# Second block: the norm behind the mixer's update from three means; first block: each sum of squares as two products

### What is the reference?

```python
# first block, per layer
x = x + 0.5 * _swiglu(_rms_norm(x, ffn1_norm[l]), ffn1_w_gu[l], ffn1_w_down[l])
x = x + _hybrid_mixer(_rms_norm(x, mix_norm[l]), w_in[l], ...)
x = x + 0.5 * _swiglu(_rms_norm(x, ffn2_norm[l]), ffn2_w_gu[l], ffn2_w_down[l])

# second block, per layer
h = _rmsnorm(x, pre_mix_norm[l])
h = _hybrid_mixer_2(h, cos, sin, w_in[l], ...)
x = x + _rmsnorm(h, post_mix_norm[l])
h = _rmsnorm(x, pre_ffn_norm[l])
h = _conv_glu_ffn(h, ffn_up[l], ffn_conv[l], ffn_conv_bias[l], ffn_down[l])
x = x + _rmsnorm(h, post_ffn_norm[l])
```

### What does the change do?

In the first block, GpSimd adds only seven of the eight squares; TensorE takes two products for the mean, one of `ssum` and one of the eighth square (`sqb[:, 1]`), both accumulated in one bank. The first sum of the program is likewise left in two parts.

In the second block, the mean of squares of the new `x` is not taken from the new `x`. With r the reciprocal root of the first norm and p = `hm` * post gain, it is r * r * mean(p * p) + 2 * r * mean(p * x) + mean(x * x). ScalarE squares `hm` and p, VectorE makes p * x, the sums of the first six chunks are made in trees (GpSimd for the squares, VectorE for p * x), and TensorE takes three means of three products each. mean(x * x) is kept in `ssum` from the norm at the start of the layer. VectorE combines the means in five operations, and threads the update of `x` between the normed chunks. GpSimd's lines that follow, the addition of odd chunks and the odd low parts, are unchanged.

```diff
         def mean_square(at, k, by_token=False):
-            pe.wait_ge(summed.sem, summed.upto(at, 7 * (k + 1) if at[0] == 2 else 7 * k))
+            pe.wait_ge(summed.sem, summed.upto(at, 6 * k))
+            pe.wait_ge(squared.sem, squared.upto(at, KC * k))
+            parts = (ssum[:], sqb[:, 1])
...
-            pe.matmul(ps[:, AUX, 0:T], ones_d[:], ssum[:], start=True, stop=True).then_inc(mean_sq.sem, 1)
+            pe.matmul(ps[:, AUX, 0:T], ones_d[:], parts[0], start=True, stop=False)
+            pe.matmul(ps[:, AUX, 0:T], ones_d[:], parts[1], start=False, stop=True).then_inc(mean_sq.sem, 1)
...
-            mean_square(at, 0)
-            mean_square_direct(at, 1)
+            def mean_of(part, chunk, run, out):
+                pe.wait_ge(run.sem, run.upto(at, 4))
+                pe.matmul(out, ones_d[:], part[:, 0], start=True, stop=False)
+                for c in (KC - 2, KC - 1):
+                    pe.wait_ge(chunk.sem, chunk.upto(at, c + 1))
+                    last = pe.matmul(out, ones_d[:], part[:, c], start=False, stop=c == KC - 1)
+                return last
+
+            mean_of(sq_out, out_sq, out_sq_run, ps[:, AUX, 0:T]).then_inc(mean_sq.sem, 1)
+            mean_of(x_post, cross, cross_run, ps[:, AUX + 1, T:2 * T])
+            mean_of(sq_post, post_sq, post_sq_run, ps[:, AUX + 1, 0:T]).then_inc(mean_sq.sem, 1)
...
-                square(at, 0, 2 * j, hm[:, 2 * j])
-                square(at, 0, 2 * j + 1, hm[:, 2 * j + 1])
-            root(at, 1)
+            act.activation(warm[:, 0:1], eps[:, 0:1], ACT.Sqrt)
+            for c in range(KC):
+                if c == 2:
                     split(at, so.slot0 + 2 + LEAD, 0, SLOT)
+                act.wait_ge(x_new.sem, x_new.upto(at, c + 1))
+                act.activation(sq_out[:, c], hm[:, c], ACT.Square).then_inc(out_sq.sem, 1)
+                act.activation(sq_post[:, c], hm[:, c], ACT.Square, scale=gains2[:, 4 * layer + 1, c:c + 1])\
+                   .then_inc(post_sq.sem, 1)
+            root(at, 1, T, False)
             split(at, so.slot0 + 3 + LEAD, 0, SLOT)
-            for c in range(KC):
-                x_ready(act, at, 0, c)
-                act.activation(sq8[:, c], x[:, c], ACT.Square).then_inc(squared.sem, 1)
-            root(at, 2)
+            act.wait_ge(next_mean.sem, next_mean.upto(at, 5))
+            act.activation(rms[:, 0:T], sqb[:, 0], ACT.Sqrt).then_inc(rooted.sem, 1)
...
                     inverse(at, 0)
+                    if layer:
+                        dve.tensor_tensor(ssum[:], rms[:, 0:T], rms[:, 0:T], ALU.mult).then_inc(x_mean.sem, 2)
...
+            def cross_of(c):
+                dve.wait_ge(x_new.sem, x_new.upto(at, c + 1))
+                dve.scalar_tensor_tensor(x_post[:, c], hm[:, c], gains2[:, 4 * layer + 1, c:c + 1], x[:, c],
+                                         ALU.mult, ALU.mult).then_inc(cross.sem, 1)
...
+            for c in range(KC):
+                if c == 2:
+                    cross_of(1)
+                    cross_add(1, 2, 0, 1)
                     split(at, so.slot0 + 2 + LEAD, 0, SLOT)
+                tile_done(dve, at, so, c // 2, c % 2)
+                dve.tensor_copy(hm[:, c], out_tile(c)).then_inc(x_new.sem, 1)
+                if c == 1:
+                    cross_of(0)
+                if 3 <= c < KC - 1:
+                    cross_of(c - 1)
+                if c == KC - 2:
+                    cross_add(2, 6, slice(2, 4), slice(4, 6))
+                    cross_add(3, 6, 2, 3)
+                    cross_of(c)
+            cross_of(KC - 1)
+            cross_add(4, 6, 0, 2)
+
+            def x_after_mix():
+                inverse(at, 1)
+                def add_post(c):
+                    dve.scalar_tensor_tensor(v[:, c], hm[:, c], gains2[:, 4 * layer + 1, c:c + 1], rstd[:, 0:T],
+                                             ALU.mult, ALU.mult).then_inc(post_v.sem, 1)
+                    if c % 2 == 0:
+                        dve.wait_ge(post_v.sem, post_v.upto(at, c + 1))
+                        dve.tensor_tensor(x[:, c], x[:, c], v[:, c], ALU.add).then_inc(x_new.sem, 1)
+                def normed(c):
+                    x_ready(dve, at, 0, c)
+                    dve.scalar_tensor_tensor(v[:, c], x[:, c], gains2[:, 4 * layer + 2, c:c + 1], sqb[:, 1],
+                                             ALU.mult, ALU.mult).then_inc(v_ok.sem, 1)
+                nm = sqb[:, 0]
+                dve.wait_ge(mean_sq.sem, mean_sq.upto(at, 3))
+                dve.tensor_tensor(nm, ps[:, AUX + 1, 0:T], rstd[:, 0:T], ALU.mult).then_inc(next_mean.sem, 1)
...
+                dve.tensor_scalar(nm, nm, EPS, None, ALU.max).then_inc(next_mean.sem, 1)
+                add_post(0)
+                add_post(1)
+                dve.wait_ge(rooted.sem, rooted.upto(at, 3))
+                dve.reciprocal(sqb[:, 1], rms[:, 0:T]).then_inc(rstd_ok.sem, 1)
+                dve.wait_ge(rstd_ok.sem, rstd_ok.upto(at, 3))
+                normed(0)
+                add_post(2)
+                for c in range(1, KC):
+                    normed(c)
+                    if c < KC - 2:
+                        add_post(c + 2)
+                    if c % 2:
+                        low_even(at, 0, c - 1)
...
-            post(1)
+            x_after_mix()
             split(at, so.slot0 + 3 + LEAD, 0, SLOT)
-            inverse(at, 2)
-            for c in range(KC):
-                dve.scalar_tensor_tensor(v[:, c], x[:, c], gains2[:, 4 * layer + 2, c:c + 1], rstd[:, 0:T],
-                                         ALU.mult, ALU.mult).then_inc(v_ok.sem, 1)
-                if c >= 2 and c % 2 == 0:
-                    low_even(at, 0, c - 2)
-            low_even(at, 0, KC - 2)
...
-            for c in range(1, KC):
+            for c in range(1, KC - 1):
                 add_square(at, k, c)
...
-            add_squares(at, 0)
+            part_add(sq_out, out_sq, out_sq_run, 1, 2, 0, 1)
+            part_add(sq_post, post_sq, post_sq_run, 1, 2, 0, 1)
+            for part, chunk, run in ((sq_out, out_sq, out_sq_run), (sq_post, post_sq, post_sq_run)):
+                part_add(part, chunk, run, 2, 6, slice(2, 4), slice(4, 6))
+                part_add(part, chunk, run, 3, 6, 2, 3)
+                part_add(part, chunk, run, 4, 6, 0, 2)
             add_odd(at, 0)
             for c in range(1, KC, 2):
                 low(at, 0, c)
```

More of the change, by code:

```diff
@@ L286, in program @@
     sq8 = at_byte("sq8", [KC, T], area + 67 * KB)
+    sq_out = at_byte("sq_out", [KC, T], area + 24 * KB)
+    sq_post = at_byte("sq_post", [KC, T], area + 32 * KB)
+    x_post = at_byte("x_post", [KC, T], area)
     hm = at_byte("hm", [KC, T], area + 44 * KB)
@@ L334, in program @@
     x_odd = sig("x_odd", 0, KC)
+    out_sq = sig("out_sq", 0, KC)
+    post_sq = sig("post_sq", 0, KC)
+    cross = sig("cross", 0, KC)
+    out_sq_run = sig("out_sq_run", 0, 4)
+    post_sq_run = sig("post_sq_run", 0, 4)
+    cross_run = sig("cross_run", 0, 4)
+    x_mean = sig("x_mean", 0, 2)
+    next_mean = sig("next_mean", 0, 5)
     projected = sig("projected", 20, 8)
-    squared = sig("squared", 3 * KC, 4 * KC, pre=KC, mid=KC)
-    summed = sig("summed", 21, 7, pre=7)
+    squared = sig("squared", 3 * KC, 2 * KC, pre=KC, mid=KC)
+    summed = sig("summed", 18, 0, pre=6)
     first_sum = sig("first_sum", 0, 0)
@@ L554, in mean_square @@
         def mean_square(at, k, by_token=False):
-            pe.wait_ge(summed.sem, summed.upto(at, 7 * (k + 1) if at[0] == 2 else 7 * k))
+            pe.wait_ge(summed.sem, summed.upto(at, 6 * k))
+            pe.wait_ge(squared.sem, squared.upto(at, KC * k))
+            parts = (ssum[:], sqb[:, 1])
             if by_token:
                 for t in range(NT):
-                    pe.matmul(ps[:, AUX, T + t:T + t + 1], ssum[:, t * P:(t + 1) * P], ones_d[:, 0:1],
-                              start=True, stop=True)
-            pe.matmul(ps[:, AUX, 0:T], ones_d[:], ssum[:], start=True, stop=True).then_inc(mean_sq.sem, 1)
+                    for part in parts:
+                        pe.matmul(ps[:, AUX, T + t:T + t + 1], part[:, t * P:(t + 1) * P], ones_d[:, 0:1],
+                                  start=part is parts[0], stop=part is parts[1])
+            pe.matmul(ps[:, AUX, 0:T], ones_d[:], parts[0], start=True, stop=False)
+            pe.matmul(ps[:, AUX, 0:T], ones_d[:], parts[1], start=False, stop=True).then_inc(mean_sq.sem, 1)
         def mean_square_direct(at, n, bank=AUX, added=1, part=None):
@@ L1145, in _ @@
             down(at, st2["down"], 0, st2["gu"])
-            mean_square_direct(at, 2, AUX, DOWN_ADDED, down_sum)
+            mean_square_direct(at, 0, AUX, DOWN_ADDED, down_sum)
     def slot_done(eng, at, st, j, g=0):
@@ L1218, in square @@
                 if c >= 3:
-                    act.wait_ge(summed.sem, summed.upto(at, 7 * k + c - 2))
+                    act.wait_ge(summed.sem, summed.upto(at, 6 * k + c - 2))
```

(79 more changed lines are left out.)

### What does the profiler show before the change?

How to read it: one execution, slowest core, us unless ns; L and a number is a source line. 1 busy time by engine, 2 the same in 40 slices (tenths; PEclk the granted TensorE clock), 3 DMA queues, 4 the chain that set the end, 5 groups by cost and what they waited for, 6 DMA issues and landing times.

```text
span 1984.9 us, 40944 instructions
## 1 busy us (share of the span) xinstructions
PE 1886.6 (95%) x15728; PEld 1848.8 (93%) x15728; DVE 1213.2 (61%) x1480; ACT 993.7 (50%) x1301; POOL 722.7 (36%) x607
## 2 busy tenths in 40 slices
PE   6999999999999999999999998997999889979997
PEld 6999999999999999999999988987999789969997
DVE  5545586666556646676665566556774755657754
ACT  4434565454344444555543456455654464556542
POOL 4661211257417621302376002503661105215631
PEclk9999999999999999999999989998999889999999
DMA  6546544456455555444564532222554423215543
GB/s 227 190 150 214 176 148 147 169 183 203 163 197 204 190 177 201 143 151 150 191 203 166 187 138 93 86 86 87 199 182 161 141 101 107 86 55 179 191 152 124
DMA packets 48938, 312.33 MB, mean 157 GB/s; under 512 B 5680, under 2 KB 6832, under 8 KB 19888
## 3 DMA queue, kind: packets, MB, share of 16 engines
q1 hardware_dynamic: 48096, 307.84, 45.2%
q10 hardware_dynamic: 720, 2.84, 0.4%
HBM read 309.61 MB, written 1.05 MB: 157 GB/s over the span
## 4 chain that ended last, share of the span: by engine, by line
PE 70%; DVE 9%; ACT 8%; DMA 7%; issue 3%; POOL 2%; ACTq 0%; DVEq 0%; SPq 0%; POOLq 0%
PE ps L545 18%; PE ps L546 17%; PE ps L547 17%; DMA raw<-in_down_dram 5%; ACT w_hi L1201 5%; DVE w_lo L1682 4%; PE ps L902 3%; PE ps L550 3%; PE ps L551 3%; PE ps L552 3%; PE ps L713 1%; PE ps L753 1%; DMA raw<-in_in_dram 1%; DVE conv L2009 1%; DVE rstd L1688 1%
## 5 line engine op out<-in xcount | busy, mean ns | idle before, releaser
L1682 DVE TENSOR_TENSOR w_lo<-raw,w_hi 128x2048 fp32r<-128x2048 f32 (+1 forms) x320 | 692.4, 2164 | 360.6 <-ACT w_hi L1201 359.9
L545 PE MATMUL ps<-xn,w_hi 128*128 128x256 f32 x2688 | 763.9, 284 | 39.4 <-DVE xn L1695 26.4
L546 PE MATMUL ps<-xn,w_hi 128*128 128x256 f32 x2688 | 755.1, 281 | 0.0
L547 PE MATMUL ps<-xn,w_lo 128*128 128x256 f32 x2688 | 754.8, 281 | 0.0
L1201 ACT ACTIVATE w_hi<-raw 128x2048 fp32r<-128x2048 f32 (+1 forms) x320 | 558.9, 1748 | 151.7 <-DMA raw<-in_down_dram 89.7
L545 PEld LDWEIGHTS ps<-xn,w_hi 128*128 128x128 f32 x2688 | 517.0, 192 | 47.5 <-DVE xn L1695 22.1
L546 PEld LDWEIGHTS ps<-xn,w_hi 128*128 128x128 f32 x2688 | 515.6, 192 | 0.7 <-issue 0.5
L547 PEld LDWEIGHTS ps<-xn,w_lo 128*128 128x128 f32 x2688 | 515.2, 192 | 0.0
L545 PE MATMUL ps<-h,w_hi 128*128 128x256 f32 x1056 | 294.4, 279 | 2.5 <-DVE w_lo L1682 2.4
L547 PE MATMUL ps<-h,w_lo 128*128 128x256 f32 x1056 | 293.7, 278 | 0.0
L546 PE MATMUL ps<-h,w_hi 128*128 128x256 f32 x1056 | 293.7, 278 | 0.0
(11 more groups left out here) (328 smaller groups left out, 2684.7 us busy)
## 6 DMA issues: line engine op xcount, KB each, us to landing
raw<-in_gu_dram SPq DMA_DIRECT2D x132, 1024.0 KB, 4.9
raw<-in_in_dram SPq DMA_DIRECT2D x68, 1024.0 KB, 4.9
raw<-in_down_dram SPq DMA_DIRECT2D x96, 704.0 KB, 4.1
raw<-in_out_dram SPq DMA_DIRECT2D x16, 1024.0 KB, 4.9
raw<-in_pb_dram SPq DMA_DIRECT2D x4, 1024.0 KB, 4.7
raw<-in_pa_dram SPq DMA_DIRECT2D x4, 1024.0 KB, 4.8
tables_all<-in_tables_dram ACTq DMA_DIRECT2D x1, 1648.0 KB, 6.8
rows<-in_rows_dram SPq DMA_DIRECT2D x2, 768.0 KB, 5.4
```

The source lines that it names most:

```text
L545: pe.matmul(out, w, xh, start=first, stop=False)
L546: pe.matmul(out, w, xl, start=False, stop=False)
L547: return pe.matmul(out, wl, xh, start=False, stop=last)
L1682: dve.tensor_tensor(w_lo[:, r, 0:elems], raw[:, k % RAW_RING, 0:elems], w_hi[:, r, 0:elems], ALU.subtract).then_inc(lo.sem, 1)
```

### What were the times without the change?

| | |
|---|---|
| time, median of 3 runs | 1983.45 us (1979.24 to 1987.24) |
| profiled execution: own time / span | 1986.72 us / 1984.9 us |
| TensorE busy | 1886.6 us, 95% of the span |
| VectorE busy | 1213.2 us, 61% |
| ScalarE busy | 993.7 us, 50% |
| GpSimd busy | 722.7 us, 36% |
| mean granted TensorE clock | 0.973 |

### What was predicted before the run?

TensorE, busy for 95% of the span, was taken to bound the kernel. Terms: +3 us first block's norms, +3 second block, +0.5 squared mean of x, about +6 us: 1989.5 us, range 1980 to 1998.

### Faster or slower?

Run time went up by 0.58%.

| | before | after |
|---|---|---|
| time, median of 12 runs | 1986.78 us (1979.17 to 1995.54) | 1998.09 us (1988.77 to 2010.95) |
| ratio to before, 95% interval | | 1.0058 (1.0032 to 1.0083) |
| profiled execution: own time / span | 1986.72 / 1984.9 us | 2010.95 / 2009.1 us |
| TensorE / VectorE busy | 1886.6 / 1213.2 us | 1895.9 / 1242.3 us |

The account below looks back on a forecast made before the run.

Parts of the forecast that it names:

- the term of the second block: Second block, norms behind the mixer: 1 to 2 us lost per layer, 3 us in all.
- The first block's sums bring nothing and cost a product per norm: First block: shorter sum removes no wait; one more product per norm, estimated 0.4 us each, six norms about 3 us.
- GpSimd makes the odd low parts only behind its last addition, so TensorE stops between chunk 0 and chunk 1: Second block: four odd additions (0.84 us) precede the first odd low part (0.79 us); chunk 1 complete near 1789.2, before 1787.15.
- The first reciprocal ends as before, and five small operations follow it at once: Second block, VectorE: first reciprocal ends near 1774 as before, five operations take 2.6 us; second reciprocal done about 1780, before 1784.8.
- The update's pace on VectorE: Second block: twelve scalings and five additions before chunk 7, 0.4 to 0.67 us each, some 7.7 us, until 1787.6.
- a quicker threading: Second block: VectorE threads updates quicker, chunk 1 near 1785, each layer keeps 4 us, about 1978 us; chance of faster 0.07.
- The half microsecond for the squared mean of `x`: The squared mean of x adds about 0.5 us to the total.
- A rival, that GpSimd's order was the main cause: Experiments' theory, second block: interleaving odd low parts brings product 48 to about 25.5 us, 7 us less in all; no chance given.

### Why was the prediction wrong?

The forecast was +6 us (1989.5 us, range to 1998); measured were +11.3 us and 1998.09 us, ratio 1.0058 (1.0032 to 1.0083). Of the distance between the two times 3.3 us are not the change's: the kernel before itself came out at 1986.78 us in 12 runs, where 3 runs had given 1983.45 us. The direction and the mechanisms were right; the term of the second block was mis-sized, 3 us forecast where 8.9 us were measured. Below, times inside that block are counted from the end of the mixer's last output product to "product 48", the 48th product of the next projection and the last of its first two output tiles.

**The first block's sums bring nothing and cost a product per norm.** Right. TensorE never waited for them there, and each norm now has a second product of 0.43 us on TensorE, the limiting engine. With this part alone the kernel took 1990.81 us against 1987.82 us, a ratio of 1.0015 (0.9988 to 1.0041): the median shows 3.0 us and the trace counts 3.8 us (seven norms, not six, and the one-column products), but the timing alone does not prove a cost.

**GpSimd makes the odd low parts only behind its last addition, so TensorE stops between chunk 0 and chunk 1.** Right, and seen: two new waits of 5.4 us, one in each layer. From the end of the second reciprocal to the first product of chunk 1 I forecast 9.2 us, and 9.7 us were measured.

**The first reciprocal ends as before, and five small operations follow it at once.** This is the step that failed. I took the saved table load and the cross products to balance, so the second reciprocal was to end 10.5 us behind the last output product; it ended at 12.3 and 13.3 us. The saving is real (with GpSimd's sums left out the first reciprocal started 0.8 us sooner than before the change), but the cross products on VectorE and the sums on GpSimd slowed each other: 1.48 us for a cross product that takes 0.48 us when GpSimd is idle. The copy of the last output chunk waited 2.47 us behind them, the first reciprocal started 4.6 and 5.2 us behind the last output product, where it had been 3.0, and VectorE then waited another 0.85 and 1.32 us for the mean of p * p. GpSimd's sum for it had been ready for 2.7 us when TensorE took it (second layer): TensorE had stood still for the late last chunk, and made the products of the other means first. What follows (five operations, two chunks of the update, the second reciprocal) took 5.05 us and not the 5.75 us forecast, so the whole miss of the second reciprocal lies ahead of these. With GpSimd's sums left out, the projection's product 48 came 3.0 and 3.5 us sooner in the two layers: most of the 3.6 and 5.3 us that they had lost.

**The main cause.** The loss behind the mixer comes from GpSimd's sums beside VectorE's cross products, 3.3 us per layer, and from GpSimd's order of odd chunks, 1.7 us; the update of `x`, moved behind the second reciprocal, costs 5.0 us and is why the shorter chain leaves no gain to set against them. The change shortens a serial chain and pays with work on VectorE and GpSimd in the one window where these two, not TensorE, set the time. The chain did shrink: the second reciprocal starts 3.3 and 2.0 us sooner than before. The three pieces were measured up to product 48 by taking each away, as the mean of the two layers, the update with the other two away already. With the first two taken away product 48 stood at 24.1 us in both layers, against 25.4 and 24.2 before the change: level, as this stage scatters by 1.2 us between executions of the same code. With the update of six chunks taken away too, it stood at 19.1 us. Before the change the update, from 1774.4 to 1780.4 us in the second layer, was itself the chain: the squares and the mean's products rode behind it chunk by chunk, and only about 2 us of them stood after the last chunk. By these rows, though no run shows it, taking the new `x` out of the mean could save little more than that tail; the update itself was not removed but moved behind the second reciprocal, where TensorE waits for the chunks.

**The other points.** The update's pace on VectorE was forecast well: 7.7 us from the second reciprocal's end to the last scaling's end, 7.9 measured, so the way to a faster kernel that I had named, a quicker threading, did not come. The half microsecond for the squared mean of `x` was not measured by itself; its one operation on VectorE in the second layer lasts 0.42 us.

A rival, that GpSimd's order was the main cause, fell: with that order alone mended, chunk 1 started 4.5 and 6.6 us sooner, but product 48 only 0.8 and 2.5 us. A further piece of that pace is a weight slot's low part on VectorE that slid behind the norm: with GpSimd's order mended, GpSimd's last odd low part took 2.60 us beside it, and 0.73 us when the slot's low part was moved right behind the first reciprocal; product 48 then came 1.4 and 0.8 us sooner.

The Trainium skill, "SBUF — State Buffer", section "Who interferes with whom", says that a VectorE instruction with two SBUF inputs contends with a GpSimd instruction that reads SBUF, and calls the ports that the two share an exclusive lock. The traces agree: cross products (two SBUF inputs) took up to 1.48 us beside GpSimd's additions and 0.48 us alone, while the copy from PSUM took 0.41 to 0.42 us in both.

**The half clock.** In the second layer 0.8 us of the 5.3 that it lost came after the first product of chunk 1. These two rows give a window and its length, the busy time (and number of instructions) of TensorE, its weight loads, VectorE, ScalarE and GpSimd, the granted clock, the DMA's share and GB/s, first before, then after:

```profile
1784.60:1796.60 12.00, 9.89 (x73) 9.92 (x74) 8.37 (x14) 8.73 (x14) 3.12 (x4) 0.86 0.21 82
```

```profile
1805.00:1819.00 14.00, 8.12 (x47) 7.85 (x48) 13.75 (x18) 5.83 (x10) 7.86 (x7) 0.59 0.10 24
```

The granted clock averages 0.86 in the one and 0.59 in the other, a mixture of the two levels: after the longer and split stop, products ran at 0.21 us start to start, the lower level (1.2 GHz), for longer: until 3.8 us behind the first product of chunk 1, against 2.4 us before. VectorE is busy for 13.75 of those 14 us. The same level slowed the means' products in the second layer (granted clock 0.72, against 1.00 in the first), where the second reciprocal came 1.0 us later than in the first. The prediction has no term for the clock.

### What carries over to other kernels?

A shorter chain of dependences pays only if the work that ran in its shadow still finds a shadow: before cutting a wait, list what the waiting engines did in it and where that goes. When VectorE and GpSimd both read two SBUF operands in the same microseconds, price them as close to taking turns (here 0.48 us became 1.48, and 0.73 us became 2.60), and check whether the operation that releases the chain (here the copy of the last output chunk) stands behind them. Shortening a sum on an engine that nobody waits for saves nothing, and the product that it adds on the engine that limits the kernel has a price, here 0.43 us a norm.

### What did the runs show of the hardware?

TensorE's pace has a second grade that the granted clock does not show. In the same 120 us of the same stage, at a granted clock of 1.00 and busy throughout, the kernel before made 1061 products and the kernel after 1021, 113 and 118 ns from start to start; the columns are the window, its length, the busy time and number of instructions of TensorE, weight loads, VectorE, ScalarE and GpSimd, the granted clock, the DMA's share and GB/s.

```profile
440.00:560.00 120.00, 120.00 (x1061) 120.00 (x1060) 69.11 (x65) 50.78 (x52) 62.80 (x54) 1.00 0.55 187
```

```profile
440.00:560.00 120.00, 120.00 (x1021) 120.00 (x1021) 64.38 (x63) 48.74 (x48) 61.04 (x51) 1.00 0.52 177
```

Both paces occur in both kernels, in stretches of tens to some hundreds of us that lie elsewhere in each execution: the kernel before had the slow one in most of its first 200 us, the kernel after at 420 to 560, 1020 to 1130 and 1380 to 1500 us. At 4% that is an estimated 8 us against 15 us, so some 7 of the 24.2 us between the two profiled spans; it may also be behind much of the spread of about 20 us between runs of one kernel. Added up from all start-to-start times, the excess over 113.3 ns comes to an estimated 14 to 29 us in the eight profiled executions, but no two of these are of one kernel, so no run here shows it. What sets the pace stays open.
